# Other places for two weight loads and for the head tiles of an encoder block

## The diff under test

`raw_kib` holds the address of each place. `F` is the start of the feed-forward tiles, which die with the last down chunk (`chunk_used` at `FIRST["k"]`). Two places, `F + 8` and `F + 16`, now join at chunk `f1` and wait for that. In exchange the place that k's chunk lies in (place 1, at 24 KiB) leaves the ring with k; `kq` and later `p_turned` lie there, and it joins again after the last `pv` product. The squares `head_a` lie at 64 KiB, the first `w_hi`, so that place joins after `roped` 2 and no longer after k's chunk. The rotation tables, `partner`, `v_rows` and `q_hi` go to the first 8 KiB of `F`.

```diff
+KQ_PLACE = 1
 TURNED_PLACES = 3, 4
...
-        if c not in JOINED.values() and not (c >= FIRST["k"] and b in TURNED_PLACES):
+        if c not in JOINED.values() and not (c >= FIRST["k"] and b in (KQ_PLACE, *TURNED_PLACES)):
             free.append((b, c))
...
-SLOT, BEFORE = places(RING, {FIRST["k"] - 1: 1, FIRST["q0"] + 1: 1, FIRST["q1"] + 1: 1, FIRST["f1"]: 1, FIRST["yf0"]: 3, FIRST["ya0"] + 1: 1, FIRST["ya1"]: 1,
-                             FIRST["ck0"]: 1, FIRST["cv"]: 2, FIRST["ffn2_1"]: 2, FIRST["ffn2_8"] + 1: 1})
+SLOT, BEFORE = places(RING, {FIRST["k"] - 1: 1, FIRST["q0"] + 1: 1, FIRST["q1"] + 1: 1, FIRST["f1"]: 2, FIRST["yf0"]: 4, FIRST["ya1"]: 1,
+                             FIRST["ya1"] + 1: 1, FIRST["out"]: 1, FIRST["cv"]: 2, FIRST["ffn2_1"]: 1, FIRST["ffn2_8"] + 1: 1})
...
-        kq = at("kq", [P, 3, TOKENS], F)
-        head_a = at("head_a", [P, 3, TOKENS], F + 6)
+        kq = at("kq", [P, 3, TOKENS], 24)
+        head_a = at("head_a", [P, 3, TOKENS], 64)
...
-        partner = at("partner", [P, 2, TOKENS], F + 12)
-        rope_cos = at("rope_cos", [P, TOKENS], F + 20)
-        rope_sin = at("rope_sin", [P, TOKENS], F + 22)
-        v_rows = at("v_rows", [P, TOKEN_TILES, N_KV, HEAD_DIM], F + 16)
+        partner = at("partner", [P, 2, TOKENS], F)
+        rope_cos = at("rope_cos", [P, TOKENS], F + 4)
+        rope_sin = at("rope_sin", [P, TOKENS], F + 6)
+        v_rows = at("v_rows", [P, TOKEN_TILES, N_KV, HEAD_DIM], F)
...
-        q_hi = at("q_hi", [P, D_TILES, 2, OWN], F + 12, F32R)
+        q_hi = at("q_hi", [P, D_TILES, 2, OWN], F + 4, F32R)
...
-        p_turned = at("p_turned", [P, TOKEN_TILES, 2, 2, OWN], F)
+        p_turned = at("p_turned", [P, TOKEN_TILES, 2, 2, OWN], 24)
...
-        raw_kib = [16, 24, 32, F + 32, F + 40, 40, 48, 56, F + 24, hi_kib[2], hi_kib[3], hi_kib[0], X, X + 8,
-                   X + 16, hi_kib[1], 8, F + 32, 0, F + 8, F, F + 16, F + 40]
+        raw_kib = [16, 24, 32, F + 32, F + 40, 40, 48, 56, F + 24, hi_kib[2], hi_kib[3], F + 8, F + 16, X, X + 8,
+                   hi_kib[0], X + 16, hi_kib[1], 8, F + 32, 0, 24, F, F + 40]
...
-            ("chunk_used", HI_LAST[3] + 1), ("chunk_used", FIRST["k"] + 1), ("v_features", 1), ("v_features", 2),
-            ("v_features", 3), V_USED, ("h_turned", D_TILES), ("zt_full", 2), ("scores", N_HEADS // 2),
+            ("chunk_used", HI_LAST[3] + 1), ("chunk_used", FIRST["k"]), ("chunk_used", FIRST["k"]), ("v_features", 1),
+            ("v_features", 2), ("roped", 2), ("v_features", 3), V_USED, ("h_turned", D_TILES), ("zt_full", 2),
             ("scores", N_HEADS // 2), ("pv", N_KV), ("pv", N_KV), ("chunk_used", FIRST["cv"] + 1))))
```

More of the change, by code:

```diff
@@ L147, in places @@
         before.append(last)
-        if c not in JOINED.values() and not (c >= FIRST["k"] and b in TURNED_PLACES):
+        if c not in JOINED.values() and not (c >= FIRST["k"] and b in (KQ_PLACE, *TURNED_PLACES)):
             free.append((b, c))
     return slot, before
-SLOT, BEFORE = places(RING, {FIRST["k"] - 1: 1, FIRST["q0"] + 1: 1, FIRST["q1"] + 1: 1, FIRST["f1"]: 1, FIRST["yf0"]: 3, FIRST["ya0"] + 1: 1, FIRST["ya1"]: 1,
-                             FIRST["ck0"]: 1, FIRST["cv"]: 2, FIRST["ffn2_1"]: 2, FIRST["ffn2_8"] + 1: 1})
+SLOT, BEFORE = places(RING, {FIRST["k"] - 1: 1, FIRST["q0"] + 1: 1, FIRST["q1"] + 1: 1, FIRST["f1"]: 2, FIRST["yf0"]: 4, FIRST["ya1"]: 1,
+                             FIRST["ya1"] + 1: 1, FIRST["out"]: 1, FIRST["cv"]: 2, FIRST["ffn2_1"]: 1, FIRST["ffn2_8"] + 1: 1})
+assert SLOT[FIRST["k"]] == KQ_PLACE
 USE = [sum(b == x and n not in JOINED for n, x in enumerate(SLOT[:JOINED.get(c, c)])) + 1 for c, b in enumerate(SLOT)]
@@ L354, in encoder_block @@
             ("chunk_used", FIRST[f"gate_up1_{PARTS[LAST][0]}"]), ("chunk_used", HI_LAST[2] + 1),
-            ("chunk_used", HI_LAST[3] + 1), ("chunk_used", FIRST["k"] + 1), ("v_features", 1), ("v_features", 2),
-            ("v_features", 3), V_USED, ("h_turned", D_TILES), ("zt_full", 2), ("scores", N_HEADS // 2),
+            ("chunk_used", HI_LAST[3] + 1), ("chunk_used", FIRST["k"]), ("chunk_used", FIRST["k"]), ("v_features", 1),
+            ("v_features", 2), ("roped", 2), ("v_features", 3), V_USED, ("h_turned", D_TILES), ("zt_full", 2),
             ("scores", N_HEADS // 2), ("pv", N_KV), ("pv", N_KV), ("chunk_used", FIRST["cv"] + 1))))
-        MEM_WITH = SLOT.index(17)
+        MEM_WITH = SLOT.index(raw_kib.index(F + 32, RING))
         def wide(ap, n=2):
```

## What the kernel has to compute

```python
h = x + 0.5 * swiglu(rmsnorm(x, g_ffn1), w1_gate, w1_up, w1_down)      # d_model 1024, d_ff 2816
p = rmsnorm(h, g_mix) @ w_in                                           # one projection
q, k, v, f, gate_f, gate_a = split(p)                                  # 16 q heads, 4 kv heads of 64
y_f = real(fft2(f over positions and 128 channels)) @ w_fourier_branch
y_a = attention(rope(rmsnorm(q, q_gain)), rope(rmsnorm(k, k_gain)), v) @ w_attn_branch
h = h + (sigmoid(gate_f) * y_f + sigmoid(gate_a) * y_a) @ w_out
h = h + cross_attention(rmsnorm(h), rmsnorm(mem)) @ w_co               # 256 rows of memory
h = h + 0.5 * swiglu(rmsnorm(h, g_ffn2), w2_gate, w2_up, w2_down)
out = rmsnorm(h, g_final)
```

## Baseline

| what | value |
|---|---|
| median time | 567.64 us (lowest 567.36) |
| the profiled execution, its time and its span | 567.32 us, 565.3 us |
| spans of the 8 cores | 564.2 to 565.3 us |
| granted TensorE clock of the cores | 0.997 to 1.000 |
| busy: TensorE matmul, VectorE, ScalarE, GpSimd | 556.7, 234.4, 172.0, 19.7 us |
| chain that ended last: TensorE, VectorE, DMA | 96%, 1%, 1% |
| read from HBM | 105.08 MB |
| last start of a matmul that reads a loaded chunk in place | 560.0 us |

### Its profile

The page is one execution under the profiler, slowest core; times in us unless marked ns, Lnnn a source line. Parts: engine busy times, 40 slices in busy tenths (PEclk is TensorE's granted clock), DMA queues, the critical chain, the costliest instruction groups (busy, mean ns, idle before and its releaser), DMA issues.

```text
span 565.3 us, 7189 instructions; the slowest of 8 cores (564.2 to 565.3 us)
## 1 busy us (share of the span) xinstructions
PE 556.7 (98%) x3105; PEld 436.2 (77%) x3105; DVE 234.4 (41%) x278; ACT 172.0 (30%) x220; POOL 19.7 (3%) x30
## 2 busy tenths in 40 slices
PE   8999999999999999999999999999999999899997
PEld 7888888888888888888888888876975667766664
DVE  3857444523342642632343437768752232221111
ACT  3745322411222322411032033444673530320021
POOL 0000000000000000000000000010005410000000
PEclk9999999999999999999999999999999999999999
DMA  8968322322422332231154533439979999999993
GB/s 242 321 214 238 135 75 86 139 74 75 142 82 74 108 116 75 80 144 56 57 174 129 180 104 119 150 111 289 333 263 312 309 326 339 348 339 341 343 320 122
DMA packets 16878, 105.79 MB, mean 187 GB/s; under 512 B 2128, under 2 KB 2768, under 8 KB 5328
## 3 DMA queue, kind: packets, MB, share of 16 engines
q1 hardware_dynamic: 16128, 104.41, 55.2%
q10 hardware_dynamic: 720, 0.94, 0.5%
HBM read 105.08 MB, written 0.26 MB: 186 GB/s over the span
## 4 chain that ended last, share of the span: by engine, by line
PE 96%; DVE 1%; DMA 1%; issue 1%; ACT 0%; SPq 0%; DVEq 0%
PE ps_b L1403 18%; PE ps_a L390 7%; PE ps_a L391 7%; PE ps_a L392 7%; PE ps_b L390 6%; PE ps_b L391 6%; PE ps_b L392 6%; PE ps_d L391 4%; PE ps_c L391 4%; PE ps_c L390 4%; PE ps_d L390 4%; PE ps_c L392 4%; PE ps_d L392 4%; PE ps_d L1427 1%; PE ps_a L1526 1%; PE ps_a L1656 1%
## 5 line engine op out<-in xcount | busy, mean ns | idle before, releaser
L542 ACT ACTIVATE w_hi<-raw 128x2048 fp32r<-128x2048 f32 (+1 forms) x33 | 61.1, 1857 | 73.8 <-PE ps_c L392 35.8
L871 DVE TENSOR_TENSOR w_lo<-raw,w_hi 128x2048 fp32r<-128x2048 f32 (+1 forms) x33 | 73.2, 2217 | 1.5 <-ACT w_hi L542 1.3
L390 PE MATMUL ps_a<-x_parts,w_hi 128*128 128x512 f32 x160 | 62.6, 392 | 0.0
L392 PE MATMUL ps_a<-x_parts,w_lo 128*128 128x512 f32 x160 | 62.3, 389 | 0.0
L391 PE MATMUL ps_a<-x_parts,w_hi 128*128 128x512 f32 x160 | 62.3, 389 | 0.0
L390 PE MATMUL ps_b<-x_parts,w_hi 128*128 128x512 f32 x144 | 56.0, 389 | 0.0
L391 PE MATMUL ps_b<-x_parts,w_hi 128*128 128x512 f32 x144 | 56.0, 389 | 0.0
L392 PE MATMUL ps_b<-x_parts,w_lo 128*128 128x512 f32 x144 | 56.0, 389 | 0.0
L1403 PE MATMUL ps_b<-raw,scaled 128*64 128x256 f32 (+1 forms) x448 | 49.9, 375 | 0.0
L1403 PEld LDWEIGHTS ps_b<-raw,scaled 128*64 128x64 f32 x448 | 30.6, 137 | 15.1 <-issue 2.1
L871 DVE TENSOR_TENSOR up_t<-ps_b,row_factor 128x1024 f32<-128x1024 f32 x10 | 12.2, 1223 | 67.2 <-PE ps_b L392 67.2
(11 more groups left out here) (255 smaller groups left out, 836.4 us busy)
## 6 DMA issues: line engine op xcount, KB each, us to landing
raw<-stream SPq DMA_DIRECT2D x89, 1024.0 KB, 10.6
raw<-stream SPq DMA_DIRECT2D x4, 768.0 KB, 5.7
first_raw<-stream SPq DMA_DIRECT2D x3, 768.0 KB, 13.0
h<-xT SPq DMA_DIRECT2D x3, 512.0 KB, 13.3
mem<-memT SPq DMA_DIRECT2D x1, 1024.0 KB, 10.9
raw<-stream SPq DMA_DIRECT2D x2, 512.0 KB, 33.6
h<-xT SPq DMA_DIRECT2D x2, 256.0 KB, 4.6
first_raw<-stream SPq DMA_DIRECT2D x1, 384.0 KB, 7.6
```

What stands on the lines that cost most here:

```text
L390: nc.tensor.matmul(out, a[0], b[0], start=start, stop=False)
L392: return nc.tensor.matmul(out, a[1], b[0], start=False, stop=stop)
L542: return nc.scalar.activation(out, in_, ACT.Copy, scale=scale)
L871: return nc.vector.tensor_tensor(out, a, b, op)
```

## Measured

New time over old: 1.010, so slower.

The changed kernel took 572.91 us (median; lowest 572.41) beside 567.36 us for the kernel before in the same comparison: a ratio of 1.010, 95% interval 1.0087 to 1.0112. It is slower by 1%, clear of the noise, where no change was forecast. In some executions the cores of one or both dies run at a lower clock and take longer, whatever the kernel: each of the two medians holds one such, without which they are 572.8 and 567.2 us, and all ratios, and the times of the experiments, are over the others. All eight cores are longer, 566.5 to 570.4 us against 564.2 to 565.3 us, at the same granted clock (0.997 to 1.000).

The account below looks back on a forecast made before the run. The prediction took TensorE to bound the kernel where the change acts. From 567.64 us, less 0 for transfers, plus 0 for moved tiles, it expected 567.6 us, with a range of 566.4 to 569.0 us.

Parts of the forecast that it names:

- TensorE sets the time, and no wait of it ends on a load: From 340 to 400 us TensorE is nearly always busy; none of its listed waits from 320 us on ends on a transfer.
- So loads move ahead: After the last down chunk, loads start earlier, by at most 19 us, or 6 us once the DMA share is 0.9 to 1.
- less 0 for transfers: Term of the sum: earlier loads take 0 us off the 567.64 us.
- What they gain is slack, not time: Loads that move ahead gain only slack in front of TensorE, an engine that waits for no load.
- A margin of some 4 us at the end: Transfers done near 556 us, ahead of the last matmuls reading them near 560 us; the margin grows but is not time.
- SyncE's last wait of 35.1 us: After its last load SyncE has 35.1 us until the result is ready.
- Moved tiles cost nothing: Term of the sum: plus 0 us for moved tiles.
- The rival, 571.6 us: Rotation tables land behind the two new loads, or the rotated heads' place holds the queue; TensorE stands some 4 us.

## Review

### Why the prediction was wrong

The main cause of the outcome: the change gave the load of the cross attention's output weights a place that comes free only after the last `pv` product (24 KiB, where the turned probabilities now lie), and not after the last scores. SyncE issues its loads in order, so it stood 9.4 us there with two loads behind whose places were free. The DMA engines fell to a share of 0.29 from 440 to 452 us, where they had 0.94. From 454 to 556 us they were full, at a share of 1.00, and could not catch up: 2.2 MB were missing by 540 us, TensorE waited 4.6 us for the last loads on the slowest core, and the kernel took 572.91 us and not 567.36 us. With that load given a place that is free earlier, the late place passed to a load three behind it, and all else of the change kept, it took 567.1 us (ratio 1.0004). With that one wait put into the kernel before, and nothing else, it took 571.7 us (ratio 1.0090).

Point by point:

- **TensorE sets the time, and no wait of it ends on a load.** True of the kernel before. But it says that loads arrive in time, not by how much, and it was used as if it said both.
- **"So loads move ahead", by up to 6 us of transfers, and so "less 0 for transfers" in the sum.** This is the step that failed. It holds for the loads near the two new places (202 GB/s against 132 from 360 to 380 us), but from 442 us on one load waits for the last `pv` product, and those behind it move back: the third load from the end landed 5.9 us later, and the term was a loss of 5.1 us of span. The prediction named the exchange, place 1 leaving the ring, and did not follow the list down to which later load takes which place. A count of places says nothing of it: from the load of `f1` on the ring has as many places as before or one more, and one load waits 9 us longer. With the early loads alone taken away the changed kernel stayed at a ratio of 1.0083, so what they moved ahead was worth nothing there.
- **What they gain is slack, not time.** Right for the two early loads. With the late place passed to a later load, the kernel took 567.1 us with the early loads and 566.9 us without, both at a ratio of 1.0004.
- **A margin of some 4 us at the end,** from transfers done near 556 us to the last matmuls that read them near 560 us, said to grow. Both size and sign were wrong. 560.0 us is the last start of such a matmul; what counts is the first matmul that reads a load. The third load from the end landed at 555.8 us and was read from 556.76 us on, so the margin on the slowest core was 1.0 us. (Core 3, where this load landed at 551.1 us, had over 4 us.) On the slowest core it shrank by the 5.9 us that this load came later, and what went beyond it became time: 5.9 less 1.0 is 4.9 us, beside the 5.1 us by which the spans differ. SyncE's last wait of 35.1 us was no slack either: its last load was issued at 525.6 us and took 32.7 us to land.
- **Moved tiles cost nothing.** Right to within 0.2%: with only them and the place behind the rotated heads left of the change, the ratio was 1.0004 (0.9992 to 1.0016).
- **The rival, 571.6 us: tables landing late, or the queue held at the rotated heads.** Near in size by chance, wrong in mechanism. The queue is held at the rotated heads (4.7 us near 402 us), but it is held there too in the two kernels at a ratio of 1.0004. The queue that cost the time stood 40 us later, at the last `pv` product.

With all DMA engines busy (a share of 0.99 to 1.00 from 500 to 540 us) the transfers ran at 336 to 346 GB/s before and at 338 to 340 after, so that there was no spare rate to make up the idle time with. The Trainium skill states in "DMA: Bandwidth & Descriptors", section Specifications, a limit of about 358 GB/s from HBM per core; the trace agrees, somewhat below it.

The Trainium skill says in "Perfetto Trace Analysis", section Optimization Strategy, that a kernel can have several regimes in which the most-contended engine changes. This trace agrees: from 340 to 380 us only TensorE is full, with the DMA engines at a share of 0.33 to 0.40 before the change; from 500 to 540 us both are, TensorE with 20.00 of 20 us and the DMA engines with 0.99 to 1.00.

### What to carry to other kernels

When a change moves buffers about, write down for each later load which buffer it takes and what that waits for, before and after, and mark each load whose wait ends later: in an in-order queue such a load holds those behind it too, even where their places are free. Give a place that comes free late to a load that stands further back in the queue, not to the next one that needs a place; here three loads further back was enough. And where the compute engine waits for no load, take the margin as a number of its own, load by load: when it lands against when the first instruction reads it. A loss beyond it shows, and here it showed 100 us behind its cause.

### What the runs showed that was not expected

A place may be free and yet unused: two loads stood with free places for the 9.4 us. Idle DMA time in one stretch is no measure of the loss: on the slowest cores a share of 0.63 from 440 to 452 us cost nothing (the changed kernel with that load's place mended and the early loads taken away, 566.9 us), and 0.48 cost 0.9% (the kernel before with the one wait altered, 571.7 us). What tells them apart is the mean rate from 360 to 540 us: 297 to 305 GB/s on every core of the three kernels without the loss, 285 to 293 GB/s on every core of the three with it.
